# Two blocks of a transformer on one core: the second mixer's gate columns side by side, two passes a piece

## What was changed

It does six things.

1. The weight matrix loses its 56 columns of zeros: the 8 columns of the log gates and the 24 of `ag` lie next to each other behind `KS`, so a piece of z0 has 416 columns. The gates tile comes fourth, `KS` third.
2. For the eight pieces of z0 VectorE first writes the low part of those 32 columns into the high tile, right behind the high part (`split_low`). The low tile is made as before.
3. `multiply_gates` takes 96 columns of the high tile (the last 32 of `KS`, 32 high, 32 low) as weights, once with `Hh` and once with `Hl`: two passes a piece on the gates tile and not three.
4. `dve_take_z` takes rows 32 to 63 and rows 64 to 95 and adds them: two products and a sum, which waits for both.
5. All 32 gates then lie in `T[2]`, input gate in rows 0 to 3, forget gate in rows 4 to 7. The turn has 32 rows. The forget gate must start at partition 0, so ScalarE issues a DMA of 4 x 512 values from `T[2]` to `T[5]`, in `("gates", 0)`.
6. The forget gate's bias leaves `("gates", 0)` for a new step `("gates", -1)`, just ahead of `("logs",)`. It waits for the DMA, and the logs wait for it (count 3 of `gate_steps` and not 2).

```diff
@@ split_low
             e.wait_ge(s_hi, n + 1)
+            if first["z"] <= n < first["z"] + 8:
+                e.tensor_tensor(wh[:, GATE_C + 32:GATE_C + 64], raw[:, GATE_C:GATE_C + 32],
+                                wh[:, GATE_C:GATE_C + 32].bitcast(F32), ALU.subtract)
...
+        GATE_C, GATE_ROWS = 384, 96
+
+        def multiply_gates(e, b, n, xh, xl, start, stop):
+
+            w = split_in[n][0][:, GATE_C - 32:GATE_C + 64]
+            e.matmul(b, w, xh, start=start, stop=False, skip_group_check=True)
+            return e.matmul(b, w, xl, start=False, stop=stop, skip_group_check=True)
@@ MIX
             MIX += [("gates", k // 2 - 1)] if k in (2, 4, 6) else [("blocks", 2 * (k // 2) + i) for i in range(2) if k < 7]
-            MIX += [("logs",)] * (k == 3)
+            MIX += [("gates", -1), ("logs",)] * (k == 3)
@@
-        Z_TILES = ((KCR, VCR, None, KS), (VS, KW, VW, Q2), (Q2 + 1, Q2 + 2, Q2 + 3))
+        Z_TILES = ((KCR, VCR, KS, None), (VS, KW, VW, Q2), (Q2 + 1, Q2 + 2, Q2 + 3))
@@ act_gates
             if k == 0:
+                e.wait_ge(s_zev, 6)
+                e.dma_start(T[5][0:4, :], T[2][4:8, :]).then_inc(s_gmf, 16)
                 e.wait_ge(s_gtr, 1)
@@ act_logs
-            e.wait_ge(s_gst, 2)
+            e.wait_ge(s_gst, 3)
@@ dve_gates
             if k == 0:
-                e.wait_ge(s_zev, 5)
-                e.tensor_scalar(zi, zi, cols[0:4, gbo:gbo + 1], None, ALU.add).then_inc(s_gst, 1)
+                e.wait_ge(s_zev, 6)
+                e.tensor_scalar(zi, T[2][0:4, :], cols[0:4, gbo:gbo + 1], None, ALU.add).then_inc(s_gst, 1)
+                e.memset(on, 1.0).then_inc(s_gst, 1)
+            elif k == -1:
+                e.wait_ge(s_gmf, 16)
                 e.tensor_scalar(zf, zf, cols[0:4, gbo + 1:gbo + 2], None, ALU.add).then_inc(s_gst, 1)
-                e.memset(on, 1.0).then_inc(s_gst, 1)
@@ dve_take_z
                 if at_ is None:
-                    for t, r0, n in ((4, 0, 4), (5, 32, 4), (2, 64, 24)):
-                        e.tensor_tensor(T[t][0:n, :], b[r0:r0 + n, :], RB[r0:r0 + n, :], ALU.mult).then_inc(s_zev, 1)
+                    for t, r0 in ((2, 32), (5, 64)):
+                        e.tensor_tensor(T[t][0:32, :], b[r0:r0 + 32, :], RB[r0:r0 + 32, :], ALU.mult).then_inc(s_zev, 1)
+                    e.wait_ge(s_zev, 5)
+                    e.tensor_tensor(T[2][0:32, :], T[2][0:32, :], T[5][0:32, :], ALU.add).then_inc(s_zev, 1)
```

More of the change, by code:

```diff
@@ L186, in build @@
         pieces_of("out1", A["w_out1"], FT, [512, 512])
-        pieces_of("z", A["w_in_2"], 8, [472, 512, 384])
+        pieces_of("z", A["w_in_2"], 8, [416, 512, 384])
         first["m"] = len(pieces)
@@ L190, in build @@
             for half in range(2):
-                c = 1368 + P * a
+                c = 1312 + P * a
                 pieces.append((A["w_in_2"][512 * half:512 * half + 512, c:c + P].rearrange("(k p) c -> p k c", p=P), 512,
@@ L242, in build @@
         s_gtr, s_gsg, s_gst, s_gac = sem("gates_turned"), sem("gates_made"), sem("gate_steps"), sem("gate_steps_act")
-        s_gtm, s_gcol = sem("log_gates_turned"), sem("log_gates_taken")
+        s_gtm, s_gcol, s_gmf = sem("log_gates_turned"), sem("log_gates_taken"), sem("forget_gates_moved")
         s_qk, s_sm, s_ex, s_nm, s_cp0, s_cp1, s_av, s_ob, s_vst = (
@@ L451, in multiply @@
                     e.wait_ge(*late[i - len(outs)])
[L452 to L455, removed]
+                if w == GATE_ROWS:
+                    m = multiply_gates(e, b, n, xh, xl, k == 0, k == nk - 1)
+                else:
+                    e.matmul(b, wh[:, o:o + w], xh, start=k == 0, stop=False, skip_group_check=joined)
+                    e.matmul(b, wh[:, o:o + w], xl, start=False, stop=False, skip_group_check=joined)
+                    m = e.matmul(b, wl[:, o:o + w], xh, start=False, stop=k == (nk - 4 if closing else nk - 1),
+                                 skip_group_check=joined)
                 if k == nk - 1:
@@ L692, in pe_first_group @@
                             e.wait_ge(*free[i])
-                        m = multiply_half(e, b, wh[:, o:o + w], wl[:, o:o + w], Hh[:, k, :], Hl[:, k, :], half,
-                                          k == 0 and half == 0, False)
+                        if w == GATE_ROWS:
+                            c = slice(256 * half, 256 * half + 256)
+                            m = multiply_gates(e, b[:, c], n, Hh[:, k, c], Hl[:, k, c], k == 0 and half == 0, False)
+                        else:
+                            m = multiply_half(e, b, wh[:, o:o + w], wl[:, o:o + w], Hh[:, k, :], Hl[:, k, :], half,
+                                              k == 0 and half == 0, False)
                         o += w
@@ L2184, in z_banks @@
         def z_banks(g):
-            rows_of = (P, P, 88, P) if g == 0 else (P,) * (4 - g // 2)
+            rows_of = (P, P, P, GATE_ROWS) if g == 0 else (P,) * (4 - g // 2)
             return [turned[4 * (g % 2) + n][0:r, :] for n, r in enumerate(rows_of)]
@@ L2225, in pe_gates @@
                 for n in range(4):
-                    m = e.transpose(gb[:, 24 * n:24 * n + 24], T[2][0:24, n * P:(n + 1) * P], ident[0:24, 0:24])
+                    m = e.transpose(gb[:, 32 * n:32 * n + 32], T[2][0:32, n * P:(n + 1) * P], ident[0:32, 0:32])
                 m.then_inc(s_gtr, 1)
@@ L2231, in pe_gates @@
                 for n in range(4):
-                    e.transpose(gb[:, 96 + 4 * n:100 + 4 * n], T[4][0:4, n * P:(n + 1) * P], ident[0:4, 0:4])
+                    e.transpose(gb[:, 128 + 4 * n:132 + 4 * n], T[4][0:4, n * P:(n + 1) * P], ident[0:4, 0:4])
             elif k == 4:
@@ L2235, in pe_gates @@
                 for n in range(4):
-                    m = e.transpose(gb[:, 112 + 36 * n:148 + 36 * n], T[7][0:36, n * P:(n + 1) * P], ident[0:36, 0:36])
+                    m = e.transpose(gb[:, 144 + 36 * n:180 + 36 * n], T[7][0:36, n * P:(n + 1) * P], ident[0:36, 0:36])
                 m.then_inc(s_gtm, 1)
@@ L2240, in act_gates @@
             if k == 0:
+                e.wait_ge(s_zev, 6)
+                e.dma_start(T[5][0:4, :], T[2][4:8, :]).then_inc(s_gmf, 16)
                 e.wait_ge(s_gtr, 1)
-                e.activation(gsig[:, :, :], turned[GATE_BANK][:, 0:96].rearrange("p (n c) -> p n c", n=4),
+                e.activation(gsig[:, :, :], turned[GATE_BANK][:, 0:128].rearrange("p (n c) -> p n c", n=4)[:, :, 8:32],
                              ACT.Sigmoid).then_inc(s_gsg, 1)
@@ L2245, in act_gates @@
                 e.wait_ge(s_gtm, 1)
-                e.activation(gcol, turned[GATE_BANK][:, 96:112], ACT.Copy).then_inc(s_gcol, 1)
-                turned_logs = turned[GATE_BANK][:, 112:256].rearrange("p (n c) -> p n c", n=4)
+                e.activation(gcol, turned[GATE_BANK][:, 128:144], ACT.Copy).then_inc(s_gcol, 1)
+                turned_logs = turned[GATE_BANK][:, 144:288].rearrange("p (n c) -> p n c", n=4)
                 e.activation(emc.rearrange("p (n c) -> p n c", n=4), turned_logs[:, :, 0:4], ACT.Exp).then_inc(s_gcol, 1)
@@ L2831, in layout @@
     q2 = [np.concatenate([aq[:, r * 64:(r + 1) * 64], aq[:, (4 + r) * 64:(5 + r) * 64]], axis=1) for r in range(4)]
-    z = np.zeros((D, 28), f)
     A["w_in_2"] = np.ascontiguousarray(np.concatenate(
-        [akc, avc, mi, z, mf, z, ag, aks, avs, akw, avw] + q2 + [mq, mk, mv, mo], axis=1))
+        [akc, avc, aks, mi, mf, ag, avs, akw, avw] + q2 + [mq, mk, mv, mo], axis=1))
     wo = i["w_out_2"][0]
```

2 lines of the change are left out of this document (1 added, 1 removed).

## The program it belongs to

```python
h = rms_norm_2(x, ln1_g[i])
z = h @ w_in[i]
mq, mk, mv, mo, mi, mf, aq, akc, avc, aks, avs, akw, avw, ag = jnp.split(z, offs, axis=-1)
...
ig = chunks(i_pre)
b = jnp.cumsum(jax.nn.log_sigmoid(chunks(f_pre)), axis=-1)
...
gates = jax.nn.sigmoid(g_pre.astype(f32).reshape(B, S, G, R, 3))
```

## Baseline

| | us |
|---|---|
| median of 3 runs | 1552.74 (1552.43 to 1553.27) |
| the profiled execution | 1552.21 |
| its span, first to last instruction | 1550.5 |
| TensorE matmul busy | 1531.1 (99%) |
| VectorE busy | 987.7 (64%) |
| ScalarE busy | 710.6 (46%) |
| GpSimd busy | 173.2 (11%) |
| mean granted TensorE clock | 0.997 of full |

### One profiled run, no edit

How to read it: one execution, slowest core, us unless ns; L and a number is a source line. 1 busy time by engine, 2 the same in 40 slices (tenths; PEclk the granted TensorE clock), 3 DMA queues, 4 the chain that set the end, 5 groups by cost and what they waited for, 6 DMA issues and landing times.

```text
span 1550.5 us, 20617 instructions
## 1 busy us (share of the span) xinstructions
PE 1531.1 (99%) x7746; PEld 1259.0 (81%) x7746; DVE 987.7 (64%) x1770; ACT 710.6 (46%) x1420; POOL 173.2 (11%) x159
## 2 busy tenths in 40 slices
PE   8999999999999999999999999999999999999998
PEld 7888888888876788888888887877777888888887
DVE  7876676643788587666772458576766555554366
ACT  7554444333557555444442344355544443433254
POOL 1221122100004202112220000000000010110000
PEclk9999999999999999999999999999999999999999
DMA  6333333334151123333333325321111333332332
GB/s 215 95 102 96 95 102 96 97 103 146 50 157 36 60 67 99 96 95 102 96 96 100 122 73 180 81 61 42 49 42 62 96 95 97 98 97 96 98 113 68
DMA packets 91971, 146.20 MB, mean 94 GB/s; under 512 B 9056, under 2 KB 30944, under 8 KB 91744
## 3 DMA queue, kind: packets, MB, share of 16 engines
q1 hardware_dynamic: 89392, 139.07, 30.1%
q10 hardware_dynamic: 2480, 5.82, 1.2%
HBM read 140.14 MB, written 2.10 MB: 92 GB/s over the span
## 4 chain that ended last, share of the span: by engine, by line
PE 94%; DVE 3%; issue 1%; DMA 1%; ACT 0%; SPq 0%; POOL 0%; DVEq 0%; POOLq 0%; ACTq 0%
PE ps L452 24%; PE ps L454 24%; PE ps L453 24%; PE ps L2118 2%; PE ps L2120 2%; PE ps L2119 2%; PE ps L491 1%; PE ps L492 1%; PE ps L493 1%; PE ps L1832 1%; PE ps L1811 1%; PE ps L1781 1%; PE ps L1408 1%; PE ps L1439 1%; DMA M<-in_x 1%
## 5 line engine op out<-in xcount | busy, mean ns | idle before, releaser
L437 DVE TENSOR_TENSOR wl<-raw,wh 128x512 fp32r<-128x512 f32 (+2 forms) x419 | 302.4, 726 | 389.7 <-ACT wh L428 389.2
L428 ACT ACTIVATE wh<-raw 128x512 fp32r<-128x512 f32 (+2 forms) x419 | 260.8, 627 | 575.8 <-PE ps L454 539.3
L452 PE MATMUL ps<-Hh,wh 128*128 128x512 f32 x1088 | 425.9, 391 | 1.0 <-DVE st L1906 1.0
L454 PE MATMUL ps<-Hh,wl 128*128 128x512 f32 x1088 | 423.6, 389 | 0.0
L453 PE MATMUL ps<-Hl,wh 128*128 128x512 f32 x1088 | 423.4, 389 | 0.0
L452 PEld LDWEIGHTS ps<-Hh,wh 128*128 128x128 f32 x1088 | 204.1, 188 | 44.5 <-issue 2.5
L454 PEld LDWEIGHTS ps<-Hh,wl 128*128 128x128 f32 x1088 | 204.1, 188 | 42.9
L453 PEld LDWEIGHTS ps<-Hl,wh 128*128 128x128 f32 x1088 | 204.2, 188 | 41.9
L452 PE MATMUL ps<-AH,wh 128*128 128x512 f32 x416 | 161.8, 389 | 0.0
L453 PE MATMUL ps<-AL,wh 128*128 128x512 f32 x416 | 161.8, 389 | 0.0
L454 PE MATMUL ps<-AH,wl 128*128 128x512 f32 x416 | 161.8, 389 | 0.0
(11 more groups left out here) (361 smaller groups left out, 2166.3 us busy)
## 6 DMA issues: line engine op xcount, KB each, us to landing
raw<-in_w_in SPq DMA_DIRECT2D x216, 256.0 KB, 2.7
raw<-in_w_out SPq DMA_DIRECT2D x104, 256.0 KB, 2.6
raw<-in_w_up SPq DMA_DIRECT2D x64, 256.0 KB, 2.8
raw<-in_w_down SPq DMA_DIRECT2D x32, 256.0 KB, 2.6
raw<-in_w_q SPq DMA_DIRECT2D x16, 256.0 KB, 2.8
raw<-in_w_o SPq DMA_DIRECT2D x16, 256.0 KB, 3.5
raw<-in_w_pg SPq DMA_DIRECT2D x16, 256.0 KB, 2.7
X<-in_xT SPq DMA_DIRECT2D x8, 256.0 KB, 5.0
```

What stands on the lines that cost most here:

```text
L428: e.activation(split_in[n][0][:, 0:width], raws[n % NRAW][:, 0:width], ACT.Copy, scale=1.0 if gain is None else gain).then_inc(s_hi, 1)
L437: e.tensor_tensor(wl[:, 0:width], raw, wh[:, 0:width].bitcast(F32), ALU.subtract).then_inc(s_lo, 1)
L452: e.matmul(b, wh[:, o:o + w], xh, start=k == 0, stop=False, skip_group_check=joined)
L454: m = e.matmul(b, wl[:, o:o + w], xh, start=False, stop=k == (nk - 4 if closing else nk - 1), skip_group_check=joined)
```

## On the chip

The kernel needs nearly the same time, 0.15% more.

| | before | changed |
|---|---|---|
| median of 20 runs, us | 1552.55 (1552.24 to 1553.44) | 1554.86 (1554.13 to 1555.80) |
| ratio | | 1.0015, 95% interval 1.0009 to 1.0021 |
| the profiled execution, us | 1552.21 | 1555.80 |
| its span, us | 1550.5 | 1554.1 |

The change makes the kernel 2.3 us slower, 0.15%. That is within the 0.2% called "same" here, but it is a difference: the interval does not hold 1. The forecast was 1554.6.

A forecast was written before the change was run, and what follows sets the result against it. TensorE, busy 1531.1 of 1550.5 us, was taken as the bound. Terms -0.97 + 2.14 + 0.69 = +1.86 on the profiled 1552.21 gave 1554.07; with 0.53 for the median, 1554.6 us, range 1551.4 to 1556.2 (8 in 10).

The forecast's parts named there:

- The passes: z0 on TensorE: one gates-tile pass fewer in each of eight pieces, gain 0.97 us, bounds 0.5 and 1.87.
- the first halves: Start of z0: three 256-column passes ahead of a wait for VectorE; their removal was to gain nothing.
- The chain to the first evictions: Behind z0: mean, power, spread and first evictions all 0.97 us sooner; TensorE's wait moves along, zero cost, 0.1 us at worst.
- the small edits: Eight 32-column subtractions on VectorE (under 0.2 us each), narrower pieces and a 32-row turn: said to cost nothing.
- The moved gate: Forget gate's bias on VectorE 2.39 us later; TensorE stalls 2.14 us ahead of piece 7 of z1, 1.17 later than before.
- The second wait: TensorE at the turn of the input gate, behind piece 7 of z1: waits to 970.28, 0.69 us more.
- The clock: Rival: granted clock falls behind the stall ahead of piece 7 of z1, 1.7 us more, 1556.3 us; chance 0.08.
- the forecast's own case: Whole kernel: stall and second wait with granted clock at full, 1554.6 us; chance 0.62.
- the forecast's own lower end: Whole kernel: the forecast's spread from 1553.5 us, full gain of the removed passes, to 1555.3.
- The DMA: Four gate rows on ScalarE's queue: landing between 953.6 and 959.5, taken as 954.5, hidden with 3.9 us to spare.

The follow-up runs named there:

- two_passes_before: The kernel before with the third pass on the gates tile left out, so its gates are less exact: 1551.73 us against 1552.48.
- early_three_passes: The changed kernel with the forget gate's bias at its old place and the second gates pass made twice: 1552.40 us against 1552.59 before.
- late_bias_before: The kernel before with only the forget gate's bias moved behind the block sums of piece 3, no DMA: 1555.52 us against 1552.48.
- half_late: The changed kernel with bias and logs between the two groups of block sums of piece 3: 1553.58 us against 1552.61 before.
- late_three_passes: The changed kernel, bias late as in the change, with the second gates pass made twice: 1555.88 us against 1552.59 before.
- dma_landing: The changed kernel with the forget gate's bias waiting for the DMA right behind the first evictions: 1554.96 us in one run, 1552.61 before.

## Review

### Why the prediction was right

**The passes.** Forecast 0.97 us up to the turn of the squares. Measured 18.23 - 17.37 = 0.86 in the change and 0.82 in two_passes_before. Each step was seen: piece 3 starts on its forecast place to 0.01 us (929.27 on an axis 0.28 later, against 928.98), piece 6 too (937.15 against 936.86), and the first halves gave nothing: the wait ahead of the restart grew from 0.38 to 0.61 us. The missing 0.1 us is in piece 6: behind a wait its first passes stand wider (939.80 - 937.15 = 2.65 for eleven passes, and not 2.53). One reading was off and did no harm: VectorE's low parts come every 2.2 to 3.3 us, not 2.2 to 2.9. The longest step is the one ahead of piece 6, where two additions to the sum of squares stand between two parts, and so it makes the wait there.

**The chain to the first evictions, and the small edits.** Moved along with z0, as forecast: early_three_passes, which keeps all of them and none of the gain, is level with before.

**The moved gate.** The bias was forecast at 958.41 and came at 958.82 - 0.28 = 958.54; the low part of piece 7 at 963.99 and came at 964.12; TensorE's piece 7 at 964.74 and came at 964.87. The stall was forecast at 2.14 and is 965.15 - 962.99 = 2.16 from the place that the pass would have had (962.76 + 0.23). This term is shown by the experiment that makes it alone: +3.04 us in late_bias_before, where the sum's terms without the gain give 2.8.

**The second wait.** Forecast 0.69, from the place that the turn would have had. Measured in the same way it is 0.57 in late_bias_before (0.50 of idle time), since the wider passes behind the stall take 0.14 of it: from piece 7 to the turn without its wait they make 4.99 and not 4.85 us. half_late and late_three_passes show 0.51 of idle time. In both profiles of the change the wait is absent, since slow passes filled it.

**The clock.** Here the forecast's own case did not hold. The prediction gave this rival 8 in 100, priced at 1.7 us on top, 1556.3 us, and named it as a sign of being wrong: "if the wait is there but the granted clock falls behind it". It happened in both profiles of the change. Eight passes at 0.43 and not 0.23 us are 1.6 us, nearly as priced; but part of that lay on top of the second wait and was no extra. From piece 7 to the turn of the input gate it is 6.62 us in the change (965.15 to 971.77) and 5.56 in late_bias_before (966.14 to 971.70), where the clock stayed at full: the fall costs 1.1 us net. The two effects must not be added, and the rival's price should have been 1555.7, not 1556.3. The stage of the change with the clock fallen is +3.06. Without it, it would be late_bias_before's +2.91 less the passes' 0.86, or 2.05. The measured median of +2.31 and +2.52 lies between the two. So that the median came out 0.3 us from the forecast is partly luck: the difference was forecast at +1.86, the likeliest case lacked a piece that some executions have, and the kernel before, taken at 1552.74 from three runs, is 1552.55 in twenty, which makes up for 0.2 of the 0.45 us that the difference is short of +2.31. The chance of that piece was set too low. How often the clock falls was not settled. In the range, the forecast's own lower end should read 1553.7 and not 1553.5 (1554.6 less the 0.9 us by which 1.87 exceeds 0.97); the range given does not hang on it.

**The DMA.** Forecast to land at 954.5. Measured 954.84 on an axis that starts its second halves at 925.01, so 954.5 on that of before. The prediction had the weights through at about 952.8, 0.97 sooner than the 953.8 of before; they landed at 954.64, which is 954.3 on that axis. The place of the landing was right, the reason given for it only in part.

### What to carry to other kernels

A pass saved on the bounding engine is worth its spacing only where no wait follows; read from the trace, wait by wait, 1.87 us of passes became 0.86. An instruction that must wait for something new is paid for by its new place in its engine's order, not by its own 0.5 us: follow who waits for it, across all engines, and take every consumer's room (here 1.2 us at one and 0.5 at the other), since the smaller one decides. Before a step is put later to give a DMA time, measure when the DMA lands: here it was there before the bias's old place in the order, and putting the bias back turned +2.3 us into 0.7 to 1.0 us less than before. Where a change is smaller than the scatter of whole runs, compare the stage between two fixed instructions.

### What the runs showed of the hardware that was not expected

- The issue of the small DMA (8 KB between two tiles) held ScalarE for 1.2 us: the row at 951.57 has 1.22 us, and the table load behind it starts at 952.82 after idle time put down to the issue. The issue of 1 MB of weights takes 0.71 us in the earlier trace rows. Here the 1.2 us were free, since VectorE took up the split behind it (954.27 + 0.62) only at 955.97.
- A pause of 2.0 us in an otherwise full TensorE was followed by a fall of the granted clock to 0.52 to 0.55 for some 3 us in two profiles, beginning about 0.3 and 1.2 us after work had resumed, and by none in two others with the same pause. The pauses of 0.91 us in half_late and of 0.99 us in dma_landing were not followed by one.
- Two DMAs of ScalarE's queue, 4.7 us apart in their issue (1 MB of weights at 946.90, 8 KB at 951.61 in dma_landing), landed 0.2 us apart, at 954.6 and 954.8. What held the small one was not tested.
